# First 256 feed-forward columns made token-major, output halves, and a shorter Newton step

**Trace summary.** One profiled execution on the slowest core, in us unless ns is written; L12 is line 12 of the kernel. 1 busy time (PEld: TensorE's weight loads), 2 busy tenths in 40 slices (PEclk: granted clock), 3 DMA queues, 4 the chain that ended last, 5 costly groups with the idle time before them and its releaser, 6 DMA issues.

```text
span 2807.2 us, 39117 instructions
## 1 busy us (share of the span) xinstructions
PE 2649.9 (94%) x15496; PEld 2304.3 (82%) x15496; DVE 1961.1 (70%) x2819; ACT 1565.7 (56%) x2266; POOL 10.9 (0%) x24
## 2 busy tenths in 40 slices
PE   7788998998999999999996999999999999999998
PEld 3677998886888888888885998887898998887898
DVE  3768887876898899889896556555555556655555
ACT  2443445653777777778775445465444445455444
POOL 0000000000000000000000000000000000000000
PEclk9889998998999999999997999999999999999999
DMA  8537984514899999999995665434565665434563
GB/s 276 188 119 261 352 311 127 174 48 133 298 365 342 334 350 350 332 344 366 335 354 189 194 185 175 141 98 128 173 188 151 202 185 176 147 97 130 164 186 115
DMA packets 349599, 616.35 MB, mean 220 GB/s; under 512 B 20705, under 2 KB 174881, under 8 KB 349409
## 3 DMA queue, kind: packets, MB, share of 16 engines
q1 hardware_dynamic: 346402, 603.35, 64.6%
q0 software_dynamic: 1872, 5.99, 0.7%
q10 hardware_dynamic: 1136, 4.44, 0.4%
HBM read 612.66 MB, written 1.05 MB: 219 GB/s over the span
## 4 chain that ended last, share of the span: by engine, by line
PE 84%; DVE 8%; ACT 4%; DMA 2%; issue 1%; DVEq 0%; ACTq 0%
PE pb L286 24%; PE pb L288 24%; PE pb L287 24%; PE pb L292 8%; DVE parts L260 2%; PE pb L408 2%; ACT parts L245 1%; DMA raw<-in_moe_w_up 1%; PE pb L2215 1%; PE pb L2671 1%; DVE raw L625 1%; DMA X<-in_x 0%; DVE hTl L421 0%; ACT pb L478 0%; DVE xn L509 0%
## 5 line engine op out<-in xcount | busy, mean ns | idle before, releaser
L260 DVE TENSOR_TENSOR parts<-raw,parts 128x1024 fp32r<-128x1024 f32 (+2 forms) x1051 | 1265.2, 1216 | 590.6 <-ACT parts L245 556.2
L245 ACT ACTIVATE parts<-raw 128x1024 fp32r<-128x1024 f32 (+2 forms) x1051 | 1103.1, 1054 | 824.6 <-PE pb L288 699.7
L286 PE MATMUL pb<-parts,arenar 128*128 128x512 f32 (+2 forms) x1696 | 667.9, 394 | 14.7 <-DVE arenar L421 6.1
L287 PE MATMUL pb<-parts,arenar 128*128 128x512 f32 (+2 forms) x1696 | 649.5, 383 | 0.0
L288 PE MATMUL pb<-parts,arenar 128*128 128x512 f32 (+2 forms) x1696 | 648.7, 382 | 0.0
L286 PE MATMUL pb<-hTh,parts 128*128 128x256 f32 x1952 | 559.5, 287 | 7.3 <-DVE hTl L421 4.9
L287 PE MATMUL pb<-hTl,parts 128*128 128x256 f32 x1952 | 558.3, 286 | 0.0
L288 PE MATMUL pb<-hTh,parts 128*128 128x256 f32 x1952 | 557.9, 286 | 0.0
L286 PEld LDWEIGHTS pb<-hTh,parts 128*128 128x128 f32 x1952 | 381.0, 195 | 11.9 <-issue 7.1
L286 PEld LDWEIGHTS pb<-parts,arenar 128*128 128x128 f32 x1696 | 321.4, 190 | 80.5 <-issue 16.3
L287 PEld LDWEIGHTS pb<-hTl,parts 128*128 128x128 f32 x1952 | 380.9, 195 | 1.8
(11 more groups left out here) (287 smaller groups left out, 1969.4 us busy)
## 6 DMA issues: line engine op xcount, KB each, us to landing
raw<-in_moe_w_gate SPq DMA_DIRECT2D x176, 512.0 KB, 5.2
raw<-in_moe_w_up SPq DMA_DIRECT2D x176, 512.0 KB, 5.3
raw<-in_moe_w_down SPq DMA_DIRECT2D x176, 512.0 KB, 5.3
raw<-in_ffn_wg SPq DMA_DIRECT2D x88, 512.0 KB, 4.3
raw<-in_ffn_wu SPq DMA_DIRECT2D x88, 512.0 KB, 3.7
raw<-in_ffn_wd SPq DMA_DIRECT2D x88, 512.0 KB, 4.4
raw<-in_ada_wT SPq DMA_DIRECT2D x80, 512.0 KB, 5.2
raw<-in_w_in SPq DMA_DIRECT2D x72, 512.0 KB, 3.7
```

The source lines that it names most:

```text
L245: a.e.activation(self.part(t, 0), self.slot(t), ACT.Copy).then_inc(*a.up(self.c.hi, t.m))
L260: v.e.tensor_tensor(self.part(t, 1), self.slot(t), self.part(t, 0).bitcast(F32), ALU.subtract).then_inc(*v.up(self.c.lo, t.m))
L286: e.matmul(o, a[0], b[0], start=start, stop=False, skip_group_check=True)
L287: e.matmul(o, a[0], b[1], start=False, stop=False, skip_group_check=True)
```

**Timings so far.**

| | before |
|---|---|
| median of 3 runs | 2807.74 us (2806.32 to 2808.96) |
| time of the profiled execution | 2809.04 us |
| span of the profiled execution | 2807.2 us |
| mean granted TensorE clock | 0.966 |
| TensorE matmuls busy | 2649.9 us (94%) |
| VectorE busy | 1961.1 us (70%) |
| ScalarE busy | 1565.7 us (56%) |
| chain that ended last | PE 84%, DVE 8%, ACT 4%, DMA 2%, issue 1% |

**Reference program.**

```python
def _rms(x, g):
    xf = x.astype(jnp.float32)
    y = xf * lax.rsqrt(jnp.mean(xf * xf, axis=-1, keepdims=True) + EPS)
    return (y * g.astype(jnp.float32)).astype(x.dtype)

def _swiglu(h, wg, wu, wd):
    return (jax.nn.silu(h @ wg) * (h @ wu)) @ wd

def second_block(x, ...):
    for l in range(DEPTH):
        x = x + 0.5 * _swiglu(_rms(x, ffn1_norm[l]), ffn1_wg[l], ffn1_wu[l], ffn1_wd[l])
        h = _rms(x, mix_norm[l])
        ...
        x = x + merged @ w_out[l]
        x = x + 0.5 * _swiglu(_rms(x, ffn2_norm[l]), ffn2_wg[l], ffn2_wu[l], ffn2_wd[l])
    return _rms(x, final_norm)
```

**Patch.** The first 256 columns of each feed-forward are computed token-major: `hT` is the stationary operand, and 128 tokens by 256 gate and 256 up columns fill one bank for each token tile. The first token tile's gate columns are issued ahead of the second tile's transposes, its up columns behind them. The products of silu and up, token-major in `hf`, are turned by four transposes into bank 6 within the second column block. In VectorE's order, one `hTl` piece of the first tile and one weight subtraction stand between the second tile's mean square and its root; ScalarE's order is changed to suit. The last two down steps go by column halves, each with its own signal, and the adds wait for their half alone. The Newton step takes the root of four times the mean square, and has three operations behind the root in place of four, with one ahead of it.

```diff
-        a.e.activation(self.rst[:, cs], self.msq[:, cs], ACT.Sqrt).then_inc(*a.up(self.c.ac, (key, "root")))
+        a.e.activation(self.rst[:, cs], self.msq[:, cs], ACT.Sqrt, scale=4.0).then_inc(*a.up(self.c.ac, (key, "root")))
     def root_dve(self, v, key, cs):
+        v.wait_ge(*v.tail)
+        v.e.tensor_scalar(u, m, -4.0, None, ALU.mult).then_inc(*v.up(dv))
         v.wait_ge(*self.c.ac.val((key, "root")))
         v.e.reciprocal(r, r).then_inc(*v.up(dv))
         v.wait_ge(*v.tail)
         if r.shape[-1] == 1:
-            v.e.scalar_tensor_tensor(out=u, in0=m, scalar=r, in1=r, op0=ALU.mult, op1=ALU.mult).then_inc(*v.up(dv))
+            v.e.scalar_tensor_tensor(out=u, in0=u, scalar=r, in1=r, op0=ALU.mult, op1=ALU.mult).then_inc(*v.up(dv))
...
-        v.wait_ge(*v.tail)
-        v.e.tensor_scalar(u, u, -0.5, 1.5, ALU.mult, ALU.add).then_inc(*v.up(dv))
-        v.wait_ge(*v.tail)
-        v.e.tensor_tensor(r, r, u, ALU.mult).then_inc(*v.up(dv, (key, "r")))
+        v.wait_ge(*v.tail)
+        v.e.scalar_tensor_tensor(out=r, in0=u, scalar=3.0, in1=r, op0=ALU.add, op1=ALU.mult).then_inc(
+            *v.up(dv, (key, "r")))
...
-    def stats_dve(self, v, st, tt):
+    def stats_dve(self, v, st, tt, between=lambda v: None):
...
                           ALU.add, ALU.add).then_inc(*v.up(dv, ((st, tt), "msq")))
+        between(v)
         self.root_dve(v, (st, tt), slice(tt, tt + 1))
...
         for tt, h in (((1, 0), (0, 1)) if by_rows else ((0, 1), (1, 0))) + ((1, 1),):
             self.xT_dve(v, st, tt, h)
         self.W.low(v, 4 if by_rows else 3)
+    def enter_ffn_act(self, a, st, x_ready, earlier):
+        self.warm_act(a)
+        earlier(a)
+        self.stats_act(a, st, 0, x_ready)
+        self.W.hi(a, 2)
+        self.square_act(a, st, 1, 0, x_ready)
+        self.xT_act(a, st, 0, 0)
+        self.square_act(a, st, 1, 1, x_ready)
+        self.xT_act(a, st, 0, 1)
+        self.root_act(a, (st, 1), slice(1, 2))
+        self.W.hi(a)
+        for h in range(2):
+            self.xT_act(a, st, 1, h)
+        self.W.hi(a)
+    def enter_ffn_dve(self, v, st, add, norm):
+        def between(v):
+            self.xT_dve(v, st, 0, 1)
+            self.W.low(v)
+        add(v, 0)
+        norm(v, 0)
+        add(v, 1)
+        self.xT_dve(v, st, 0, 0)
+        self.W.low(v)
+        norm(v, 1, between)
+        self.W.low(v)
+        for h in range(2):
+            self.xT_dve(v, st, 1, h)
+        self.W.low(v)
     def hT_lhs(self, k, tt):
         return tuple(h[:, k, tt * P:(tt + 1) * P] for h in self.hT)
...
@@ -1383,9 +1423,8 @@
         for i, o in ((0, 0), (1, S)):
             for k0 in (0, 4):
                 m, (wh, wl) = K.W.take(t, (st, "gu"[i], j, k0))
-                if j == 0 and i == 0:
-                    for tt in range(2):
-                        K.x_done(t, st, tt, k0 // 4)
+                if j == 1 and i == 0 and k0:
+                    self.first_turn_pe(t)
                 for f in range(2):
                     b = c.bk[self.bank(2 * j + f)]
                     if i == 0 and k0 == 0:
                                 tuple(h[:, k0 + k, :] for h in K.hT), k0 + k == 0, k0 + k == 7)
                 x.then_inc(*t.up(c.pe, ("w", m), *([(st, "h", j)] if i and k0 else [])))
+    def first_pe(self, t, tt, loads, part):
+        K, c, st = self.K, self.K.c, self.st
+        b = c.bk[tt]
+        for k0 in (0, 4):
+            if tt == 0:
+                loads[part, k0] = K.W.take(t, (st, "gu"[part], 0, k0))
+            m, (wh, wl) = loads[part, k0]
+            K.x_done(t, st, tt, k0 // 4)
+            if part == 0 and k0 == 0:
+                t.wait_ge(*b.turn((st, "first", tt)))
+            for k in range(4):
+                x = mm3(t.e, b.t[:, part * 256:part * 256 + 256], K.hT_lhs(k0 + k, tt), (wh[:, k, :], wl[:, k, :]),
+                        k0 + k == 0, k0 + k == 7)
+            keys = ([("w", m)] if tt else []) + ([(st, "first", tt)] if part and k0 else [])
+            if keys:
+                x.then_inc(*t.up(c.pe, *keys))
+    def first_turn_pe(self, t):
+        K, c, st = self.K, self.K.c, self.st
+        b = c.bk[6]
+        t.wait_ge(*b.turn((st, "firstT")))
+        for tt in range(2):
+            t.wait_ge(*c.bk[tt].out.val((st, "first", tt)))
+            for f in range(2):
+                o = f * S + tt * P
+                m = t.e.transpose(b.t[:, o:o + P], self.hf[:, tt, f * P:(f + 1) * P], K.C["ident"])
+        m.then_inc(*t.up(c.pe, (st, "firstT")))
+    def first_act(self, a, tt):
+        c, st = self.K.c, self.st
+        b = c.bk[tt]
+        a.wait_ge(*c.pe.val((st, "first", tt)))
+        a.e.activation(self.tmp[:, tt, :], b.t[:, 0:256], ACT.Silu).then_inc(*a.up(c.ac, (st, "first silu", tt)))
+    def first_dve(self, v, tt):
+        c, st = self.K.c, self.st
+        b = c.bk[tt]
+        v.wait_ge(*c.ac.val((st, "first silu", tt)))
+        v.e.tensor_tensor(self.hf[:, tt, :], self.tmp[:, tt, :], b.t[:, 256:512],
+                          ALU.mult).then_inc(*v.up(b.out, (st, "first", tt)))
+    def first_parts(self):
+        return ((self.st, "firstT"), 6, *(x[:, 0:2, :] for x in self.hid))
+    def hid_ready(self, q, ft):
+        if ft < 2:
+            q.wait_ge(*self.K.c.bk[6].out.val((self.st, "firstT")))
+        else:
+            q.wait_ge(*self.K.c.dv.val((self.st, "hid", ft)))
     def down_mm(self, t, ft, tt, h, wh, wl):
         b = self.K.c.bk[4 + 2 * tt + h]
         if ft == 0:
...
@@ -1415,17 +1505,15 @@
         K, c = self.K, self.K.c
         loads = []
-        for tt in range(2):
-            for ft in range(18, 22):
-                if tt == 0:
-                    loads.append((ft, *K.W.take(t, (self.st, "d", ft))))
-                ft, m, (wh, wl) = loads[ft - 18]
-                t.wait_ge(*c.dv.val((self.st, "hid", ft)))
-                for h in range(2):
-                    x = self.down_mm(t, ft, tt, h, wh, wl)
-                keys = [("w", m)] if tt else []
-                if ft == 21:
-                    keys.append((self.st, "y", tt))
+        order = [(ft, h) for ft in (18, 19) for h in range(2)] + [(ft, h) for h in range(2) for ft in (20, 21)]
+        for tt in range(2):
+            for ft, h in order:
+                if tt == 0 and h == 0:
+                    loads.append(K.W.take(t, (self.st, "d", ft)))
+                    t.wait_ge(*c.dv.val((self.st, "hid", ft)))
+                m, (wh, wl) = loads[ft - 18]
+                x = self.down_mm(t, ft, tt, h, wh, wl)
+                keys = ([("w", m)] if tt and h else []) + ([(self.st, "y", tt, h)] if ft == 21 else [])
                 if keys:
                     x.then_inc(*t.up(c.pe, *keys))
...
-            if ft >= 4:
+            if ft in (4, 5):
+                a.wait_ge(*c.bk[ft - 4].out.val((st, "first", ft - 4)))
+            elif ft >= 4:
                 a.wait_ge(*c.dv.val((st, "hid", ft - 4)))
...
+            if ft in (4, 5):
+                v.wait_ge(*c.pe.val((st, "firstT")))
...
         K = self.K
-        K.enter_pe(t, self.st)
-        for j in range(11):
+        K.stats_pe(self.st)
+        loads = {}
+        K.xT_pe(t, self.st, 0)
+        self.first_pe(t, 0, loads, 0)
+        K.xT_pe(t, self.st, 1)
+        self.first_pe(t, 0, loads, 1)
+        for part in range(2):
+            self.first_pe(t, 1, loads, part)
+        for j in range(1, 11):
             self.up_pe(t, j)
-            if 0 < j < 10:
+            if j < 10:
                 self.down_pe(t, 2 * j - 2)
                 self.down_pe(t, 2 * j - 1)
...
     def act(self, a, x_ready, earlier=lambda a: None):
         K, c = self.K, self.K.c
-        K.enter_act(a, self.st, x_ready, earlier)
+        K.enter_ffn_act(a, self.st, x_ready, earlier)
         if self.first:
             a.wait_ge(*c.dv.val(("cn", 512, 1)))
             K.row_load(a, 3, bcast(K.A["norm_g"][1, 0], D))
-        for j in range(11):
+        for tt in range(2):
+            self.first_act(a, tt)
+            K.W.hi(a)
+        K.parts_act(a, *self.first_parts()[:3])
+        K.W.hi(a, 2)
+        for j in range(1, 11):
             K.W.hi(a, 4)
             self.hid_act(a, j)
-            if 0 < j < 10:
+            if j < 10:
                 K.W.hi(a, 2)
     def dve(self, v, add, norm):
         K, c, st = self.K, self.K.c, self.st
-        K.enter_dve(v, st, add, norm, by_rows=True)
-        for j in range(11):
+        K.enter_ffn_dve(v, st, add, norm)
+        for tt in range(2):
+            self.first_dve(v, tt)
+            K.W.low(v)
+        K.parts_dve(v, *self.first_parts())
+        K.W.low(v, 2)
+        for j in range(1, 11):
             K.W.low(v, 4)
             self.hid_dve(v, j)
-            if 0 < j < 10:
+            if j < 10:
                 K.W.low(v, 2)
         if self.first:
             for i, half, part, banks in ((0, 1, 2, (0, 1)), (1, 0, 1, (2, 3)), (1, 0, 0, (0, 1))):
...
-            v.wait_ge(*c.pe.val((st, "y", tt)))
```

(38 more changed lines are left out.)

**Effect.** New time over old: 0.9908, so faster.

| | before | after |
|---|---|---|
| median | 2807.03 us (4 runs, 2803.41 to 2808.96) | 2779.03 us (4 runs, 2775.64 to 2786.28) |
| ratio, 95% interval | | 0.9908 (0.9894 to 0.9923) |
| profiled execution, its span | 2809.04 us, 2807.2 us | 2778.63 us, 2776.8 us |
| mean granted clock of that execution | 0.966 | 0.976 |

The changed kernel is 28 us faster. The 35 runs of the kernel before that stood beside the experiments had medians of 2803.40 and 2804.15 us; the changed kernel did not run beside those. So it is open whether all 28 us or nearer 25 are the change's.

A forecast was written before the change was run, and what follows sets the result against it. TensorE waits at feed-forward entries for a VectorE and ScalarE chain. Per entry 2.2 + 1.7 + 0.65 + 0.2 - 0.5 = about 4.2 us, cut to 3.5; four give 14, first about 0, ends about 2: 2792 us, range 2782 to 2803.

The forecast's parts named there:

- The first feed-forward: First feed-forward's entry: bound by VectorE and loads, so a gain of about 0.
- everything else: Ends of the three feed-forwards before the mixers and the end of the last: about 2 us gained together.
- The idle time at an entry: Feed-forward entry: 24 matmuls start near 2167, keeping some 2 us of 4.2 us of TensorE waits (3.57 plus 0.67).
- The half clock at an entry: After the entry's pause: about 6.8 us at half speed, 3.4 us lost; half counted as regained, 1.7 us.
- The halves, 0.65 us at each of four entries: Entry chain: by column halves one of two adds, half of 1.29 us, leaves the chain, saving 0.65 us.
- An entry as a whole: Each of four entries: about 4.2 us gained, cut to 3.5 because the waits overlap; four give 14 us.
- The Newton step, 0.2 us at an entry: Norm at each of four entries: one tiny operation saved, about 0.2 us.

**Why the prediction was right in direction and too small.**

The main cause of the gain is the early start: the first token tile's matmuls run while the second tile is normed, which takes away TensorE's long pause at a feed-forward's entry and, with it, the half clock that followed. With the early start alone undone the kernel took 2798.93 us against 2779.03, 19.9 us of the gain; with the early start and the token-major form alone, 2787.82 us against 2803.40 before. The traces say the same by place. This table adds up the five feed-forwards, each from the matmul before its entry (ten before, behind the experts) to the last one ahead of the next stage, and the rest of the program, for one profiled execution of each kernel:

| kernel | five feed-forwards, us | the rest, us |
|---|---|---|
| before | 1029.8 | 1769.5 |
| changed | 1009.9 | 1759.8 |
| changed, without the halves | 1008.7 | 1769.2 |
| changed, with the old Newton step and without the halves | 1009.9 | 1768.9 |
| changed, without the early start | 1026.9 | 1769.7 |
| before, with the pause filled by transposes that nothing reads | 1019.2 | 1770.0 |
| before, with the new Newton step | 1029.2 | 1760.8 |
| the last, with one operation put back | 1029.3 | 1762.8 |

In the feed-forwards the early start alone gives all of the 19.9 us, and undoing it loses 17.0 of them; of the halves and the Newton step these traces show no gain there. The other 9.7 us between the first two rows lie in stages that the change touches in their norms alone or not at all.

The forecast was 2792 us (2782 to 2803), 15.7 us below the 2807.74 us then known. Measured were 28.7 us below that. The step that failed is the price of all that lies outside the four entries of the layers' feed-forwards: the first feed-forward was put at about 0, and everything else at about 2 us. In the profiled pair they gave 3.4 and 9.7 us. Two terms of the entries were mis-sized as well. Point by point:

- The idle time at an entry: right. About 2 us of 4.2 were to stay, and 2.13 us stayed.
- The half clock at an entry: mis-sized. Half of 3.4 us was counted as regained. In truth the clock never fell at the last three entries (1.00 over 20 us where it was 0.83). With dummy transposes in the old pause, and nothing else changed, the clock stayed up too, and that alone shortened the entries by 2.3 to 2.5 us. So the term is all of it, but "all" is about 2.4 us and not 3.4; that part of the slow time was waiting anyhow is the likely reason, and not shown.
- The halves, 0.65 us at each of four entries: wrong in place. They act on the output of a feed-forward, and only one of the four entries follows one; two follow a mixer and one the experts. At that one the wait fell by 0.9 us, but the earlier need of the last inner tile, which the forecast didn't see, makes three feed-forwards about 0.55 us longer at their ends, with a new wait of 0.31 us in each.
- An entry as a whole: 4.2 us, cut to 3.5 "because the waits overlap". Measured were 4.0, 4.2 and 3.9 us, so the cut was a mistake. That the sum before the cut was right is luck: too little clock (1.7 for 2.4 us) stood against halves where there are none. With the old Newton step and no halves the two entries behind a mixer still gained 4.0 and 3.9 us, which is 2.1 of idle time and 2.4 of clock less 0.5 for the added transposes. At the fourth, behind the experts, the trace shows 6.0 us, but the three kernels with the old pause gained 2.4 to 3.3 us there as well, so about 3 us are the change's. Four entries give some 15 us where 14 were forecast.
- The first feed-forward "about 0": wrong. It took 211.0 to 211.2 us in the three kernels with the early start and 213.5 to 217.0 in the five without; 214.4 became 211.0. VectorE and the loads were to bound it as a whole, but its entry has pauses too, of 2.37 and 4.44 us.
- The Newton step, 0.2 us at an entry and part of the last 2 us: too small by the medians. Alone it took 2797.01 us, 6.4 us below the kernel before, and with a dummy operation added back 2803.12 us. The 0.19 us is right for one operation, which occurs 27 times. But two kernels that both have the early start and no halves differ by 1.6 us with the new step and the old one, 2786.21 and 2787.82 us. What it gives in the changed kernel is therefore open.
- The 9.7 us outside the feed-forwards have no cause that was shown. Two of the four traces with the new Newton step have them, two do not, and the one with the operation put back has most of them.
- About 4 us of the 28.7 may be no gain at all: the first three runs of before, 2807.74 us in the median, stand against 35 later ones with medians of 2803.40 and 2804.15 us.

Much of this goes with the clock. Each run comes with its span and mean granted clock, and the time at half clock is twice the missing share of the clock times the span. Over 84 runs of all eight kernels, spans that differ within one kernel go with that time at 0.36 us for each us (correlation 0.90). The mean of 35 runs of before is 180 us at half clock, of the four after 139: 41 less, at 0.36 about 15 us of the 25 between their mean spans (2802.8 and 2778.2). But the one experiment that changed the clock by itself, the filled pause, took some 28 us of half clock away and shortened the mean span by 6.9 us, 0.24 us for each; by that the 41 are worth 10 us. So 10 to 15 us are the clock's by this estimate, and the rest is left for shorter waits. For the Newton step alone against the one with the dummy operation it is 167 against 174 us, about 2.5 us at 0.36 of the 5.1 between their mean spans. In which stage the Newton step would keep the clock up was not found.

The Trainium skill describes this gate ("TensorE: Matmul & The Clock Gate", section "The HAM clock gate"): it has two levels, follows how busy the array has been, and the window in which that is watched runs freely and is not reset when the kernel starts. The traces agree with the first two: 0.50 and 1.00 are the only levels in the records, and at the layers' last three entries the fall came after a pause of 3.57 us and not where single pauses were 1.02 us at most, or 1.92 us without the halves. No run here tests the third.

**What to carry to other kernels.**

Price a pause of TensorE by what it does to the clock of the matmuls behind it as well as by its length, and take the second price from a stretch that already runs without the pause: in the kernel before, 20 us from the mixer's entry on had 17.99 us of TensorE's work at a clock of 1.00, those from the feed-forward's entry 15.75 us at 0.83. Work that is ready can go into the pause even if it delays the next tile's norm: the second tile's transposes came 1.9 us later behind the first tile's (6.49 us in place of 4.61), and the entry still gained 4 us. Count a saved term only where the edited code runs: the halves at one entry of four, the Newton step at all 27 places that call it. Compare two kernels over many runs, side by side, when single runs of one kernel differ by up to 17 us (2799.00 to 2816.21).

**What the runs showed of the hardware.**

A stage that none of the edits touched beyond its norm differed by about 3 us between kernels, and the clock accounts for it. Here are 50 us of the first mixer, from matching places: before, then the new Newton step alone.

```profile
1752.00:1802.00 50.00, 48.26 (x254) 39.72 (x252) 28.13 (x63) 19.17 (x30) 0.00 (x0) 0.90 0.53 160
```

```profile
1746.00:1796.00 50.00, 48.25 (x274) 40.13 (x272) 30.66 (x73) 20.05 (x34) 0.00 (x0) 0.97 0.55 172
```

Busy time is equal to 0.01 us, but 274 matmuls went through in place of 254. The changed kernel's trace has 0.90 there too, so this is no part of the gain. A single trace can thus put some us into a stage that no edit explains; the sum of busy time hides it, and the count of instructions and the granted clock show it.

The clock can also fall without a pause. In the stretch above, the kernel before issues 32 matmuls of 30 columns, and the trace shows no idle time of TensorE around them; the clock then fell to 0.50:

```profile
1753.56 3.65 PE L2671 MATMUL pb<-arena,raw 128*128 128x30 f32 x32
1757.80:1761.20 3.40, 3.40 (x9) 2.65 (x8) 0.19 (x2) 0.00 (x0) 0.00 (x0) 0.50 0.99 295
```

With the new Newton step alone, the same 32 were followed by full speed:

```profile
1747.52 3.65 PE L2673 MATMUL pb<-arena,raw 128*128 128x30 f32 x32
1751.00:1755.00 4.00, 4.00 (x21) 3.31 (x21) 0.95 (x5) 1.06 (x2) 0.00 (x0) 1.00 0.98 285
```

So equal work can meet either clock, and counting long pauses alone does not foretell where it falls.
